# Routing tile by tile inside the output projection, with a short direct table for the first four expert pairs

## The diff under test

The order of the row tiles becomes prompt 0, samples, prompt 1, 2, 3. The router no longer reads normed rows: its weights are multiplied once by the layer norm's scale, and their column sums are taken out (divided by 1024), so that the product with the rows before the norm, times the inverse deviation, plus a corrected bias, gives the logits; this runs once, in the input projection. Each tile is chosen from (with VectorE's max instruction), ranked and tabled by itself, between the projection's products. The first four pairs get a table of their own: ranks are compared directly with the 64 slots of each expert, and one product by the row numbers gives the rows. The full table of all pairs, with the choice weights, is made after pair 0's gate and up products. The last prompt tile is stored from ScalarE's DMA queue, and the twelfth expert is loaded as soon as four tiles are stored. Two of five expert loads are issued when the last projection ends, three when the last tile is normed; before, all five came at the projection's end, ahead of the last store.

The core of the diff:

```diff
+MARK = 1024
+QUICK = 4
+ORD = (0, 4, 1, 2, 3)
...
+    put("before", P, (p[:, None] < p[None, :]) - MARK * np.eye(P))
...
+        PE_STEPS = [("rank", 0), ("rank", 1), ("rank", 2), ("rank", 3), ("table", 0), ("table", 1), ("table", 2), ("table", 3),
+                    ("rank", 4), ("first", 4), ("table", 4)]
+        DVE_STEPS = [("read", 0), ("pick", 0), ("read", 1), ("pick", 1), ("read", 2), ("pick", 2), ("read", 3), ("pick", 3),
+                     ("slots", 0), ("slots", 1), ("slots", 2), ("slots", 3), ("read", 4), ("pick", 4), ("first", 4), ("slots", 4)]
...
-            for t in range(TT):
-                if t == TT - 1:
-                    sp.wait_ge(s_y, TT)
-                    for s in range(3, 8):
-                        load_parts(s, experts_d[s])
-                sp.wait_ge(s_x1, t + 1)
+            for i in range(TT - 1):
+                t = ORD[i]
+                sp.wait_ge(s_x1, i + 1)
                 rows = P if t < 4 else NS
                 sp.dma_start(x1_d[t * P:t * P + rows], x_tm[0:rows, t, :]).then_inc(s_x1s, 16)
-            sp.wait_ge(s_gx[0], 16)
-            sp.wait_ge(s_x1t, TT)
-            sp.wait_ge(s_x1s, 16 * TT)
+            sp.wait_ge(s_x1s, 16 * (TT - 1))
             load_parts(11, experts_d[11])
+            sp.wait_ge(s_y, TT)
+            for s in range(3, 5):
+                load_parts(s, experts_d[s])
+            sp.wait_ge(s_x1, TT)
+            for s in range(5, 8):
+                load_parts(s, experts_d[s])
...
+            pe.wait_ge(s_tri, 1)
+            pe.wait_ge(s_cst, 16)
+            pe.wait_ge(s_row_w, rows_written(RG, 4))
+            mm(ps[:, 7, 0:72], C("ones"), sums, start=True, stop=True).then_inc(s_tri, 1)
...
+            def turn_rows_of(i, ks=range(KD)):
+                t = ORD[i]
                 r = P if t < 4 else NS
...
+                pe.wait_ge(s_yu, i + 1 if ks[0] == 0 else TT + 1)
+                pe.wait_ge(s_x1c, i)
+                for k in ks:
                     m = tr(ps[:, 4 + k // 4, (k % 4) * P:(k % 4) * P + r], x_tm[0:r, t, k * P:(k + 1) * P], r)
                 m.then_inc(s_x1t, 1)
...
+            def router(i, ks=range(KD)):
+                r = P if ORD[i] < 4 else NS
+                pe.wait_ge(s_x1c, i + 1 if ks[0] == 0 else TT + 1)
+                if i == 0:
+                    pe.wait_ge(s_tri, 3)
+                else:
+                    pe.wait_ge(s_msk, picked_by(("read", i - 1)))
+                for k in ks:
+                    m = mm(ps[0:r, 6, i * 36:(i + 1) * 36], x1T[:, k, 0:r], wr[:, k, :],
+                           start=k == 0, stop=k == KD - 1)
+                if k == KD - 1:
+                    m.then_inc(s_lg, 1)
+            def ranks(i):
+                pe.wait_ge(s_msk, picked_by(("pick", i)))
+                if i == 0:
+                    pe.wait_ge(s_tri, 4)
+                elif i == TT - 1:
+                    pe.wait_ge(s_msk, picked_by(("slots", i - 1)))
+                for c in range(2):
+                    mm(rank_of[:, i], before, chosen[:, c, i], start=i == 0 and c == 0, stop=c == 1, skip_group_check=True)
+                for c in range(2):
+                    m = mm(rank_of[:, i + 1:TT + 1], ones, chosen[:, c, i:i + 1].to_broadcast([P, TT - i, NE]),
+                           start=False, stop=i == TT - 1 and c == 1, skip_group_check=True)
+                m.then_inc(s_pre, 1)
+            def first_tables(i, pairs=range(QUICK), step="slots"):
+                pe.wait_ge(s_msk, picked_by((step, i)))
+                for n in pairs:
+                    m = mm(first_table[:, 0, 0] if n == 0 else first_table[:, 1, n - 1],
+                           first_oh[i % 3][:, n].rearrange("p e r -> p (e r)"), token[:, i],
+                           start=i == 0 and n < 2, stop=i == TT - 1, skip_group_check=True)
+                m.then_inc(s_pre, 1)
+            def stay_active(n):
+                for _ in range(n):
+                    mm(ps[:, 0, 0:P], ident, ident, start=True, stop=True)
+            for i in range(1, TT):
...
+                        if (i, half, k) == (3, 0, 4):
+                            router(1)
+                            turn_rows_of(2)
+                        elif (i, half, k) == (4, 0, 4):
+                            turn_rows_of(3)
+                        elif (i, half, k) == (4, 1, 4):
+                            ranks(2)
+                            ranks(3)
+                            turn_rows_of(4, range(4))
+                        elif (i, half, k) == (4, 1, 6):
+                            first_tables(0)
...
+                    if half == 0:
+                        if i == TT - 1:
+                            m.then_inc(s_yh, 1)
+                        if i == 2:
+                            router(0)
+                        elif i == 3:
+                            router(2)
+                        elif i == 4:
+                            router(3)
+                            ranks(0)
+                            ranks(1)
                 m.then_inc(s_y, 1)
...
+                if i == 1:
                     pe.wait_ge(s_cbu, 9)
...
+                    turn_rows_of(0)
+                elif i == 2:
+                    turn_rows_of(1)
+            router(4, range(4))
+            turn_rows_of(4, range(4, KD))
+            first_tables(1)
+            router(4, range(4, KD))
+            first_tables(2)
+            first_tables(3)
+            stay_active(10)
+            ranks(4)
+            first_tables(4, range(1), "first")
+            first_tables(4, range(1, QUICK))
+            stay_active(14)
...
+            def all_slots():
+                for n in range(2 * TT):
+                    if n % TT == 0:
+                        pe.wait_ge(s_oh, n // TT + 1)
+                    m = mm(ps[:, 6, 256:256 + EVEN], oh_lo[:, n], oh_hi[:, n], start=n == 0, stop=n == 2 * TT - 1)
+                m.then_inc(s_ohu, 1)
+            def choice_weights():
+                pe.wait_ge(s_wt, 1)
+                for g in range(2):
+                    for c in range(2):
+                        mm(ps[c * CAP:(c + 1) * CAP, 5, g * TT:(g + 1) * TT], ident[:, g * CAP:(g + 1) * CAP], wts[:, c, :],
+                           start=True, stop=True, skip_group_check=True)
+                mm(ps[NS:2 * NS, 5, 2 * TT:2 * TT + 1], ident[:, 0:NS], wts[:, 0, 1:2], start=True, stop=True,
+                   skip_group_check=True).then_inc(s_wc, 1)
+            pe.wait_ge(s_x1c, TT + 1)
             turn_tokens(0, 0, 16)
             for n in range(PAIRS):
                 u = n % 2
                 pe.wait_ge(s_xc, n + 1)
                 gate_up(pair_slots(n), u, lambda s: (s_e[pair_slots(n)[s]], 16 * ((2 * n + s) // SLOTS + 1)))
+                if n == 0:
+                    choice_weights()
+                    all_slots()
                 turn_tokens(n + 1, (n + 1) % 4, 16 * ((n + 1) // 4 + 1))
+                if n == 1:
+                    pe.wait_ge(s_row, 1)
...
+            merged_high(2)
+            std(0, P)
+            merged_high(3)
+            copy_x1(0)
+            std(1, NS)
+            merged_high(4)
+            copy_x1(1)
+            for i in range(2, TT):
+                if i < TT - 1:
+                    std(i, P)
+                copy_x1(i)
+            std(4, P)
+            act.wait_ge(s_x1, TT)
+            act.dma_start(x1_d[ORD[4] * P:(ORD[4] + 1) * P], x_tm[:, ORD[4], :]).then_inc(s_ln1, 16)
...
-            pool.wait_ge(s_x1s, 16 * TT)
-            pool.wait_ge(s_idx, 1)
+            pool.wait_ge(s_x1s, 16 * (TT - 1))
+            pool.wait_ge(s_ln1, 48)
...
+                if n < QUICK:
+                    pool.wait_ge(s_qi, 1 if n == 0 else 2)
+                elif n == QUICK:
+                    pool.wait_ge(s_idx, 1)
+                gather(xg[n % 4], (idx_q if n < QUICK else idx_i)[:, n:n + 1], s_gx[n % 4])
...
+                if n == 13:
+                    dve.wait_ge(s_par, 80)
+                    ch.link(v.tensor_tensor(shift_w, wr[:], lnf[:, KD:2 * KD].unsqueeze(2).to_broadcast([P, KD, NG + NE]), ALU.mult))
+                    ch.link(v.tensor_tensor(wr[:], wr[:], lnf[:, 0:KD].unsqueeze(2).to_broadcast([P, KD, NG + NE]), ALU.mult))
+                    v.tensor_reduce(sums[:, 36:72], shift_w.rearrange("p k n -> p n k"), AX, ALU.add)
+                    v.tensor_reduce(sums[:, 0:36], wr[:].rearrange("p k n -> p n k"), AX, ALU.add).then_inc(s_tri, 1)
+            dve.wait_ge(s_tri, 2)
+            v.tensor_tensor(br[:], br[:], ps[:, 7, 36:72], ALU.add)
+            v.scalar_tensor_tensor(wr[:], ps[:, 7, 0:36].unsqueeze(1).to_broadcast([P, KD, NG + NE]), -1.0 / D, wr[:],
+                                   ALU.mult, ALU.add).then_inc(s_tri, 1)
...
+            def norm_tile(i):
+                r = P if ORD[i] < 4 else NS
+                dve.wait_ge(s_y, i + 1)
+                y_rows(i, 0)
+                y_rows(i, 1).then_inc(s_yu, 1)
+                if i == 0:
```

(175 more changed lines are left out.)

294 lines of the change are left out of this document (101 added, 193 removed).

## The computation

```python
def layer_norm(x, g, b):
    mu = mean(x); var = mean((x - mu)**2)
    return (x - mu) * rsqrt(var + LN_EPS) * g + b

def hier_moe(x, ...):                      # t = x, rows of 1024
    g_logit = t @ w_rg + b_rg              # 4 groups
    g_idx = argmax(g_logit)
    g_w = softmax(g_logit)[g_idx]
    e_logit = (t @ w_re + b_re)[g_idx]     # the 8 experts of that group
    e_val, e_idx = top_k(e_logit, 2)
    e_w = softmax(e_val) * g_w
    combine = sum(one_hot(g_idx * 8 + e_idx, 32) * e_w)
    hid = silu(t @ w_eg) * (t @ w_eu)      # per expert, 128 hidden columns
    return (hid * combine) @ w_ed

def decoder_layer(x, ...):
    y, st = token_mixer(x, ...)            # retention and block attention, gates, then y = merged @ w_out
    x = layer_norm(ALPHA * x + y, ln1_g, ln1_b)
    x = layer_norm(ALPHA * x + hier_moe(x, ...), ln2_g, ln2_b)
    return x, st
```

## Where the time went without the edit

| what | before |
|---|---|
| median time | 644.87 us |
| profiled execution: its time, its span | 645.41 us, 643.6 us |
| PE (TensorE matmul) busy in the span | 604.2 us (94%) |
| DVE (VectorE) busy | 301.0 us (47%) |
| ACT (ScalarE) busy | 150.9 us (23%) |
| POOL (GpSimd) busy | 71.0 us (11%) |
| DMA mean rate | 196 GB/s |

### One profiled run, no edit

One profiled execution on the slowest core, in us unless ns is written; L12 is line 12 of the kernel. 1 busy time (PEld: TensorE's weight loads), 2 busy tenths in 40 slices (PEclk: granted clock), 3 DMA queues, 4 the chain that ended last, 5 costly groups with the idle time before them and its releaser, 6 DMA issues.

```text
span 643.6 us, 10433 instructions
## 1 busy us (share of the span) xinstructions
PE 604.2 (94%) x4204; PEld 484.7 (75%) x4204; DVE 301.0 (47%) x591; ACT 150.9 (23%) x305; POOL 71.0 (11%) x75
## 2 busy tenths in 40 slices
PE   5999999999998999899999999999986899999984
PEld 5999776789975665799999999988876555555431
DVE  5434452544427767624435545465468122222237
ACT  4101011210046345700002121221020322323222
POOL 0101400300032000000000000000002133322115
PEclk9999999999999999999999999999979899999998
DMA  9635211346406727232343321199186899999865
GB/s 346 223 94 165 71 66 66 108 154 207 140 2 197 203 56 221 63 99 71 127 149 119 126 66 54 55 395 415 70 314 240 327 403 418 415 416 413 323 244 215
DMA packets 46383, 126.38 MB, mean 196 GB/s; under 512 B 6305, under 2 KB 19745, under 8 KB 42114
## 3 DMA queue, kind: packets, MB, share of 16 engines
q1 hardware_dynamic: 40288, 114.10, 49.0%
q0 software_dynamic: 4752, 8.93, 3.8%
q10 hardware_dynamic: 1298, 2.73, 1.1%
HBM read 116.49 MB, written 17.43 MB: 208 GB/s over the span
## 4 chain that ended last, share of the span: by engine, by line
PE 83%; DVE 7%; DMA 4%; ACT 3%; issue 2%; SPq 0%; POOLq 0%; DVEq 0%; ACTq 0%
PE ps L747 9%; PE ps L745 9%; PE ps L746 9%; PE ps L1163 9%; PE ps L740 6%; PE ps L1178 4%; PE ps L830 4%; PE ps L832 3%; PE ps L831 3%; PE ps L1038 3%; PE ps L1039 3%; PE ps L1037 2%; PE ps L1103 2%; PE ps L1104 2%; PE ps L1105 2%
## 5 line engine op out<-in xcount | busy, mean ns | idle before, releaser
L745 PE MATMUL ps<-xa_hi,w_hi 128*128 128x272 f32 x496 | 143.4, 289 | 0.9 <-DVE o_parts L1791 0.9
L747 PE MATMUL ps<-xa_hi,w_lo 128*128 128x272 f32 x496 | 143.3, 289 | 0.0
L746 PE MATMUL ps<-xa_lo,w_hi 128*128 128x272 f32 x496 | 142.7, 288 | 0.0
L1601 DVE CAST w_hi<-w_ring 128x1024 fp32r<-128x1024 f32 x49 | 35.2, 718 | 139.5 <-PE ps L747 66.3
L745 PEld LDWEIGHTS ps<-xa_hi,w_hi 128*128 128x128 f32 x496 | 93.4, 188 | 2.1 <-issue 2.0
L746 PEld LDWEIGHTS ps<-xa_lo,w_hi 128*128 128x128 f32 x496 | 93.4, 188 | 0.0
L747 PEld LDWEIGHTS ps<-xa_hi,w_lo 128*128 128x128 f32 x496 | 93.2, 188 | 0.0
L1603 DVE TENSOR_TENSOR w_lo<-w_ring,w_hi 128x1024 fp32r<-128x1024 f32 x49 | 61.7, 1259 | 1.7
L1163 PE MATMUL ps<-arena,work 128*64 128x256 f32 x416 | 52.8, 390 | 2.2 <-ACT work L1438 2.2
L1542 POOL DMA_INDIRECT work<-x_rows,idx_i x13 | 13.3, 1026 | 324.2 <-DVE idx_i L2015 296.1
L1163 PEld LDWEIGHTS ps<-arena,work 128*64 128x64 f32 x416 | 31.3, 140 | 16.8 <-ACT work L1438 2.7
(11 more groups left out here) (311 smaller groups left out, 986.4 us busy)
## 6 DMA issues: line engine op xcount, KB each, us to landing
w_ring<-w_tiles SPq DMA_DIRECT2D x52, 512.0 KB, 3.7
arena<-experts SPq DMA_DIRECT2D x26, 1024.0 KB, 13.8
arena<-experts SPq DMA_DIRECT2D x26, 512.0 KB, 16.8
arena<-kT_pool SPq DMA_DIRECT2D x16, 256.0 KB, 3.1
out<-arena SPq DMA_DIRECT2D x4, 1024.0 KB, 6.2
arena<-v_pool SPq DMA_DIRECT2D x16, 256.0 KB, 3.0
arena<-token_rows SPq DMA_DIRECT2D x8, 512.0 KB, 7.1
arena<-w_out SPq DMA_DIRECT2D x5, 512.0 KB, 4.4
```

The lines of the kernel that those rows point to most:

```text
L745: mm(out, w_hi[b][:, w], x_hi[:, k_x, cols], start=start, stop=False)
L746: mm(out, w_hi[b][:, w], x_lo[:, k_x, cols], start=False, stop=False)
L747: return mm(out, w_lo[b][:, w], x_hi[:, k_x, cols], start=False, stop=stop)
```

## Measured

Run time went up by 1.0%.

The changed kernel took 651.43 us in the median of 4 runs (651.32 to 653.45), the kernel before 644.85 us beside it. The ratio is 1.0103, with a 95% interval of [1.0075, 1.013]: about 1% slower, where 4.7 us less was forecast. The profiled execution took 651.33 us, its span is 649.5 us (before: 645.41 and 643.6).

What follows compares the result with a forecast made beforehand. One serial chain between output projection and expert stage was taken as the bound: gather 7.1 us earlier, less 1.2 for moved products and 1.2 for store and stalls, nets 4.7, so 640.2 us, range 636.8 to 643.4.

Steps and rivals of the forecast that it cites:

- The forecast for the start of pair 1: Behind pair 0's first products: gather 7.1 us earlier, less 1.2 and 1.2 given back, net 4.7 us earlier.
- end of the last projection: On TensorE: stays near 475.5 us, as samples' transposes and router leave its end but rank products enter.
- from there to pair 0's index: Residual, statistics, normalising, small dependent operations, rank, one-hot and table follow the projection; the index is there at 484 us.
- from the index to the gather's start: Before pair 0: the gather begins about 1.2 us after its index, at 485.2 instead of 494.90.
- the gather: Pair 0's rows: 7 us beside five expert loads, against 4.47 on quiet queues, landing at 492.3, 7.1 earlier.
- products moved behind pair 0: Full slot table and choice weights after pair 0's first products: about 1.2 us more TensorE work.
- store and small stalls: Last normed tile, now full, stored on another queue while experts load: 1.2 us allowed, small stalls included.
- the strongest way to a slower kernel: Last tile's store takes 17.4 us from 480, gather 8 behind it, landing at 506.5: 653 us; slower had chance 0.05.
- The assumption that an earlier gather moves the end one for one: In the sixteen pairs TensorE is busy throughout, so an earlier first gather moves the end almost one for one.
- The twelfth expert: Its load, in the DMA queues, only fills quiet DMA time; no term in the sum.

## Afterwards

### Why the prediction was wrong

The forecast was 640.2 us (636.8 to 643.4), faster; the kernel took 651.43 us beside 644.85.

**The main cause.** In the changed kernel the last row tile's store and pair 0's gather run beside five expert loads, which before were done when the gather began. With these five loads cut to one sixteenth (three pairs reading other experts' weights, no TensorE instruction changed in size), the changed kernel took 642.26 us, 0.53% less than the kernel before beside it, instead of 1.03% more; the same cut left the kernel before where it was (645.26 beside 645.16 us). About 10 us, more than the whole loss of 6.6, hang on these loads. In the traces pair 1's products start at 515.46 with the loads and at 504.54 without, 10.9 us apart, and the parts add up to that: the gather starts 4.3 us earlier (490.52 for 494.84), because the store lands in 3.2 us instead of 8.7; it takes 4.44 us instead of 8.74, another 4.3; and TensorE, which waited less, was at full clock when the rows came, 0.9 us in turning pair 0's rows (1.06 for 1.96) and 1.4 in its gate and up (3.67 for 5.09). That last 1.4 is no part of the loss against the kernel before, which took 5.04 us for the same products in its profile.

**The sum, term by term.** The forecast for the start of pair 1 was missed by 11 us in the profiled executions (4.7 earlier forecast, 6.35 later measured). These terms make it up (times and lengths in us):

| term | forecast | measured |
|---|---|---|
| end of the last projection | 475.5 | 480.6 |
| from there to pair 0's index | 8.5 | 9.2 |
| from the index to the gather's start | 1.2 | 5.0 |
| the gather | 7 | 8.7 |
| products moved behind pair 0 | 1.2 | 1.55 |
| store and small stalls | 1.2 | in the rows above; beside them 0.9 in pair 0's turning, at a lower clock |

So two steps failed, of about the same size. The projection's end was put at 475.5, where the samples' turning had ended before, and came 5.1 us later, and the price of the transfers beside the expert loads was too low: 3.8 us more until the gather starts and about 1.5 more in the gather, against 1.2 allowed. The second decided the sign, as an experiment shows: with small loads the projection ended as late (480.4), and the kernel was still faster than the kernel before.

**Why the loads got there.** Three of the loads wait in the changed kernel until the last tile is normed, and two until the last projection ends. That end was 470.2 before, since the samples came last and their logits and turning lay behind it; with the samples second it is 480.6. The last tile is also a full one: 512 KB to store instead of 128. I had both facts in view (the diff shows the order of the loads, the profile stores of 8.7 to 17.4 us), named them as the strongest way to a slower kernel, and then allowed 1.2 us for store and small stalls together. That allowance is the term that failed: the store alone held the gather 4 us beyond its index plus start (489.8 plus about 1). I had also read a row wrongly. The 8.7 us of the kernel before is a median over four stores of 512 KB: the two issued behind expert loads took 19.5 and 14.2 us, the two in a quiet stretch 2.7 and 3.3. So stores behind loads in the same queue took 14.2 to 19.5, and the 8.7 us that the changed kernel's store then took agree with the median by chance. The slower kernel of that warning, 653 us, came near the measured time by errors that offset: it had the store take 17.4 us from 480, and the store took 8.7 from 485.2; its landing at 506.5 also counts about 1.1 us for the gather's start that the sentence doesn't name (480, 17.4 and 8 give 505.4).

**The price of the gather.** I took 7 us beside the loads; it took 8.74 to TensorE's start, near the gathers of a loaded stage (8.0). Right in kind, about 1.5 us short. The Trainium skill, page "DMA: Bandwidth & Descriptors", section "Queues, rings and completion order", says that each DMA engine takes turns between the queues of the different issuing engines, packet by packet. The runs agree in this much: from a queue of its own the store passed the three loads that had been issued with it (8.7 us, their two parts 14.1 and 15.5; the samples' store of before, behind five loads in their own queue, took 17.4), but another queue was no quiet way (3.2 us with small loads). The store's share was small: 0.52 MB in 8.7 us is 60 GB/s of 386 in all.

**The end of the projection.** I put it at 475.5 us, as the sum of the same TensorE work. It was 480.6, and the index of pair 0 came at 489.8 instead of 484; from the projection's end to the index the forecast nearly held (8.5 us forecast, 9.2 measured). The largest part seen is a hole of 3.7 us between 440 and 460 (TensorE busy 16.33 of 20 us), with a granted clock of 0.83 from 450 to 460; no run closed it, so its share of the 5 us is read from the trace and not shown by a run. The choice of each tile now stands in VectorE's order between the norms, so the turning of one tile waits for the residual behind the pick of another (2.85 us). I had summed TensorE's work and not followed this exchange between two engines. Turning the samples earlier took 2 us off that wait, and a new one of 1.7 us and a lower clock took its place; the time did not fall. What closing the hole would bring stays open.

**The moved products.** I forecast 1.2 us for the full slot table and the choice weights behind pair 0's first products. They took 1.55 (from 511.79 to 513.34). Right in kind, 0.35 us short. The clock in pair 0's turning, 0.9 us, was not in my sum.

**The idea of the change.** Routing tile by tile does bring pair 0's index forward, by 4.1 us (489.80; before, the index was written at 493.96). With the loads out of the way that shows at the end: 642.26 us against 645.26 for the kernel before with the same small loads, 3.0 less. So the gain was lost to contention, not absent; but it is small. With a quiet gather (4.47 us for 7) and nothing for the store, the forecast's own terms would have given 8.4 us. The late end of the projection (5.1) and the index chain (0.7) account for most of that difference, so the forecast would have been too good without any contention too.

**The assumption that an earlier gather moves the end one for one.** It fails as soon as it is bought with expert loads. With three of them held back until the gather had landed, pair 1 started 9.1 us earlier than in the changed kernel, but the last products of the stage only 4.9 us (614.3 for 619.2), as TensorE waited 4.0 us for weights. In the changed kernel the DMA engines are full there (a share of 1.02 to 1.03, 415 to 417 GB/s, from 540 to 600 us), so the stage has two bounds close to each other, TensorE's pace and the bytes of the experts, and 4.7 MB pushed into it come out at the end. That kernel took 649.37 us, 0.51% above the kernel before beside it. So it recovers part of the loss, and none of the orders of the loads that were tried recovers it all.

**The twelfth expert** was issued at 474.20, ahead of the other five instead of behind the first gather. It didn't run beside the store or the gather: it had landed by 480.4, and the DMA rate from 480 to 481 was 0. No run varied it; its effect by itself was not measured.

### What to carry to other kernels

When a change makes a critical small transfer earlier or larger, list the bulk transfers in flight at its new time, not at its old one: here 10 us hung on loads that cost the old schedule nothing. A queue of its own lets a store pass bulk loads, but not at its quiet speed; keep the time between the last result and the first gather free, unless the bulk would then be late further on, which is to be checked against the later stage's DMA share. Where a row gives a median over several transfers, look at each of them before it becomes a price: the median of 8.7 us here stood for two stores of about 3 us and two of 14.2 and 19.5. And where work of a second engine is threaded between products of the first, walk the order of both. A wait of two or three microseconds can cost more than it shows: the granted clock was 0.83 in the stretch behind the wait of 2.85 us, and 0.71 in that of the wait of 1.73.

### What was not expected of the hardware

- Holding back three of five loads took 1.0 to 1.3 us off the store (8.7 to 7.7 and 7.4); cutting all five took 5.5 (3.2). What was issued ahead of the store, 3.1 MB in another queue, of which 0.75 had been moved by 484, held it up more than what was issued with it.
- TensorE's filler products did not keep the clock up in the changed kernel. The granted clock was 0.50 from 486 to 494, with TensorE busy for 6.7 of these 8 us, before the long wait began. With 28 filler records ending at 496.81 and 6.77 us of idleness behind them, the turning of pair 0's rows took 1.96 us and its gate and up 5.09. With 1.0 us of waiting before the same work the two took 1.06 and 3.67. The length of the wait alone doesn't sort the profiles: with 1.87 us (three loads behind the gather) they took 1.06 and 3.67, with 2.01 (the same and the samples turned early) 1.40 and 6.04, with 3.17 (the kernel before) 1.06 and 5.04. The cause stays open.
- The filler products themselves ran slowly in the changed kernel (28 in 5.66 us) and fast in the one with small loads (28 in 3.37 us), at the same place of the program.
